# Last expert's bias products moved ahead, and the last layer norm shared by three engines, in a mixture-of-experts layer on one Trainium2 core

## The chip, the core and the metric

The kernel runs on one NeuronCore of a Trainium2 chip. TensorE (PE) multiplies matrices, VectorE (DVE) and ScalarE (ACT) work element by element, GpSimd (POOL) makes a few constants at the start, and SyncE (SP) issues the transfers between HBM and SBUF. Each engine has its own instruction stream; they are ordered by semaphores alone, which the program sets and waits on by hand. The metric is the device time of one execution in microseconds.

## The reference

One encoder layer on 256 tokens of width 1024, all in float32:

```python
def layer_norm(x, g, b):
    mu = jnp.mean(x, axis=-1, keepdims=True)
    var = jnp.mean(jnp.square(x - mu), axis=-1, keepdims=True)
    return (x - mu) * lax.rsqrt(var + LN_EPS) * g + b

def expert_block(e, tok):
    gu = ht_pad[tok] @ w_gu[e] + b_gu[e]
    gate = jnp.minimum(gu[:, :D_FF], SWIGLU_LIMIT)
    up = jnp.clip(gu[:, D_FF:], -SWIGLU_LIMIT, SWIGLU_LIMIT)
    act = (up + 1) * (gate * jax.nn.sigmoid(SWIGLU_ALPHA * gate))
    return act @ w_down[e] + b_down[e]

x = layer_norm(ALPHA * x + hybrid_mixer(x), ln1_g, ln1_b)
h = topk_moe(x)          # 32 experts, each token goes to 4, rows scaled by the gates and summed
x = layer_norm(ALPHA * x + h, ln2_g, ln2_b)
```

Each expert has 1024 x 2048 gate and up weights and 1024 x 1024 down weights. Nearly all of the 436 MB that the kernel reads are these.

## The kernel before

The mixer takes the first 190 us or so. Then the 32 experts follow in 16 pairs. SyncE streams their weights through a ring of 23 slots of SBUF (`arena`), in the order in which TensorE uses them; TensorE frees a slot (`half_free`) and SyncE refills it. Up to 64 tokens (`CAP`) are taken per expert in one round; a branch on the fullest expert (`over`) leads to further rounds or, in this data, straight to `ending()`.

The tokens (`xs`) are two tiles of 128 partitions, t = 0 and 1, and each row of 1024 is handled as two halves of 512 columns, since a PSUM bank holds 512 floats. The sum of `ALPHA * x` and the experts' rows grows in the four banks of `wide`, bank 2t + half. Four more banks, `gate_ps`, `up_ps`, `down_ps` and `turn_ps`, hold an expert's gate part, its up part, its down product and the transposes.

Experts 30 and 31 are handled by `last_pair()` and `ending()` on TensorE. `last_pair` ends with the down product of expert 30 in `down_ps` (function `down`, its closing bias product on L1157), which ScalarE and VectorE copy to SBUF (L714 and L1790, semaphores `ye_ready` and `ye2_ready`), and with four products that add these rows into `wide` (L1277). Then, in `ending()`, `last_half(h, part)` computes half h of expert 31's down product in two parts, each with a quarter of the weights (`w_last`): first, if part is 0, a product that puts the bias into the bank (L1284, bfloat16), then the weights (L1290). h = 0 goes to `down_ps`, h = 1 to `up_ps`. ScalarE copies each half to SBUF (L748), and `last_combine(t, h)` adds it to bank 2t + h of `wide` (L1298).

The second layer norm follows on VectorE: moments of each bank (L1629), the variance (L1632, L1633), a square root on ScalarE (`root`, L670), a reciprocal (`invert`, L1637), and `finish(t)`, which does two instructions for each half: (z - mean) * gain (L1853) and * rstd + shift (L1855). Each finished half raises `normed`, and SyncE writes it out (L543). SyncE goes through the four halves in the order (t, half) = (0,0), (0,1), (1,0), (1,1), and waits for each before it issues its transfer. Gain and shift of the norm are loaded to all partitions behind the last weights (L528, L529, semaphore `ln2_in`).

## Time and profile before

| | us |
|---|---|
| median of 3 runs | 1104.95 |
| lowest and highest of the 3 | 1104.03, 1105.33 |
| the profiled execution, its own time | 1105.42 |
| its span in the trace | 1103.70 |
| TensorE busy | 1047.4 (95%) |
| VectorE busy | 317.9 (29%) |
| ScalarE busy | 102.3 (9%) |
| mean HBM rate | 397 GB/s |

The span runs from the first to the last instruction of the trace; the execution's own time has 1.72 us more around it. A time such as 1080.28 is counted from the start of the span. A busy share says nothing of what bounds a stretch; for that the chain of waits is read, which goes back from the last instruction to whatever released each step. A float32 product stands in the trace as two records of TensorE, so four products are eight records.

### The profile page before, as it was taken

To read this page: it belongs to the slowest core of one execution; us is meant where nothing else is said; L and a number is where in the kernel's file an instruction comes from. 1 tells how busy PE (TensorE), PEld (TensorE's weight loads), DVE (VectorE), ACT (ScalarE), POOL (GpSimd) and SP (SyncE) were. 2 spreads that over 40 slices of the span, in tenths; PEclk is the share of its full clock that TensorE was granted. 3 is DMA by queue.
4 is the path that set the end of the run, shared out by engine and by line. 5 is a ranking of instruction groups with operands and counts; after the bars stand their busy time and mean duration, and the time that the engine had idled before them with its cause. 6 is when DMAs were issued, how large, how long until landed. Compare 5 with 4: busy or idle time off the path is not lost.

```text
span 1103.7 us, 11090 instructions
## 1 busy us (share of the span) xinstructions
PE 1047.4 (95%) x4894; PEld 545.1 (49%) x4894; DVE 317.9 (29%) x540; ACT 102.3 (9%) x168; POOL 5.0 (0%) x17
## 2 busy tenths in 40 slices
PE   9999999999999999999989898989989898989996
PEld 7855445455555556463535444454535252535442
DVE  2898786411212112121212112121111111112023
ACT  0021112110101010000000001010101000000001
POOL 1000000000000000000000000000000000000000
PEclk9999999999999999999999999999999999999998
DMA  9934797899999999999999999999999999999994
GB/s 287 415 129 191 304 422 276 345 428 428 426 433 433 428 430 432 430 428 434 426 435 431 429 428 432 430 430 430 429 433 432 429 430 430 431 430 429 417 421 185
DMA packets 29795, 437.84 MB, mean 397 GB/s; under 512 B 3728, under 2 KB 4304, under 8 KB 6480
## 3 DMA queue, kind: packets, MB, share of 16 engines
q1 hardware_dynamic: 29344, 436.86, 94.0%
q8 instruction: 41, 0.67, 0.2%
q10 hardware_dynamic: 400, 0.23, 0.1%
q14 instruction: 10, 0.08, 0.0%
HBM read 435.80 MB, written 1.05 MB: 396 GB/s over the span
## 4 chain that ended last, share of the span: by engine, by line
PE 53%; DMA 41%; DVE 4%; SPq 1%; issue 1%; ACT 0%; DVEq 0%
DMA arena<-in_w_gu_dram 36%; PE bank L1123 23%; PE bank L883 9%; PE bank L1171 8%; PE wide L1106 4%; PE bank L1098 3%; DMA arena<-in_w_down_dram 3%; DMA arena<-in_w_in_dram 2%; PE bank L805 1%; PE bank L1017 1%; PE bank L1290 1%; PE bank L1136 1%; SPq L428 1%; DVE feat L1790 0%; DVE work L1784 0%
## 5 line engine op out<-in xcount | busy, mean ns | idle before, releaser
L1123 PE MATMUL bank<-arena,feat 128*64 128x512 f32 x2048 | 465.6, 605 | 36.0 <-DMA arena<-in_w_gu_dram 35.3
L1123 PEld LDWEIGHTS bank<-arena,feat 128*64 128x64 f32 x2048 | 214.6, 139 | 265.4 <-issue 165.6
L1770 DVE TENSOR_SCALAR work<-bank 128x512 f32<-128x512 f32 x32 | 22.1, 692 | 420.2 <-PE bank L1123 420.2
L1171 PE MATMUL bank<-arena,work 128*64 128x512 f32 x480 | 106.3, 595 | 4.4 <-DMA arena<-in_w_down_dram 2.4
L1171 PE MATMUL bank<-arena,feat 128*64 128x512 f32 x480 | 108.9, 594 | 0.0
L1790 DVE COPY feat<-bank 64x512 f32<-64x512 f32 x31 | 21.3, 688 | 248.4 <-PE bank L1157 248.4
L1171 PEld LDWEIGHTS bank<-arena,feat 128*64 128x64 f32 x480 | 62.5, 137 | 33.2
L708 ACT ACTIVATE bank<-work 128x512 f32<-128x512 f32 x32 | 19.2, 601 | 551.4 <-DVE work L1770 551.4
L1171 PEld LDWEIGHTS bank<-arena,work 128*64 128x64 f32 x480 | 34.5, 137 | 67.5 <-issue 58.7
L883 PE MATMUL bank<-arena,work 128*128 128x512 f32 x144 | 63.9, 594 | 0.0
L1098 PEld LDWEIGHTS bank<-work,xs 128*128 128x128 f32 x480 | 54.7, 192 | 9.4 <-issue 9.4
L1098 PE MATMUL bank<-work,xs 128*128 128x128 f32 x480 | 57.6, 278 | 0.0
L1106 PE MATMUL wide<-feat,work 128*128 128x512 f32 x120 | 55.5, 605 | 0.0
L805 PE MATMUL bank<-feat,arena 128*128 128x256 f32 x192 | 42.4, 381 | 1.2 <-DMA arena<-in_w_in_dram 1.1
L883 PEld LDWEIGHTS bank<-arena,work 128*128 128x128 f32 x144 | 27.0, 190 | 32.6 <-issue 32.5
L805 PEld LDWEIGHTS bank<-feat,arena 128*128 128x128 f32 x192 | 36.2, 190 | 6.9 <-DMA arena<-in_w_in_dram 2.0
L714 ACT ACTIVATE feat<-bank 64x512 f32<-64x512 f32 x31 | 18.3, 591 | 213.3 <-PE bank L1157 213.3
L1106 PEld LDWEIGHTS wide<-feat,work 128*128 128x128 f32 x120 | 21.6, 190 | 31.7 <-issue 31.7
L1017 PE MATMUL bank<-bias,sel 96*64 96x512 bf16 x128 | 35.1, 386 | 0.0
L883 PE MATMUL bank<-arena 128*128 128x512 f32 x60 | 27.6, 598 | 0.0
L1772 DVE TENSOR_SCALAR work<-bank 128x512 f32<-128x512 f32 x32 | 22.1, 692 | 8.9 <-PE bank L1017 8.9
L1136 PEld LDWEIGHTS bank<-ident,work 128*128 128x128 f32 x128 | 14.6, 141 | 19.7 <-issue 18.1
(195 smaller groups left out, 564.5 us busy)
## 6 DMA issues: line engine op xcount, KB each, us to landing
arena<-in_w_gu_dram SPq DMA_DIRECT2D x42, 4096.0 KB, 44.6
arena<-in_w_down_dram SPq DMA_DIRECT2D x21, 4096.0 KB, 46.5
arena<-in_w_gu_dram SPq DMA_DIRECT2D x40, 1024.0 KB, 24.4
arena<-in_w_gu_dram SPq DMA_DIRECT2D x18, 2048.0 KB, 16.7
arena<-in_w_down_dram SPq DMA_DIRECT2D x9, 2048.0 KB, 18.0
arena<-in_w_down_dram SPq DMA_DIRECT2D x16, 1024.0 KB, 19.2
arena<-in_w_in_dram SPq DMA_DIRECT2D x14, 1024.0 KB, 25.6
arena<-in_w_gu_dram SPq DMA_DIRECT2D x4, 3072.0 KB, 46.7
```

What stands on the lines that cost most here:

```text
L708: act.activation(sig, gate_c, ACT.Sigmoid, scale=SW_ALPHA).then_inc(sig_ready, 1)
L805: mm = pe.matmul(ps[:, i * SEQ:(i + 1) * SEQ], weight(k, i), rhs(k), start=(k == 0), stop=(k == ks - 1))
L883: mm = pe.matmul(ps[:, :], lhs[:, k, :], w[:, k, :], start=(start and k == 0), stop=(k == n - 1), skip_group_check=True)
L1017: return pe.matmul(ps[half * CAP:(half + 1) * CAP, :], select(i, e), bias3[:, col:col + 512], start=start, stop=not start)
L1098: mm = pe.matmul((turn_ps, down_ps)[k // 4][:, (k % 4) * P:(k % 4 + 1) * P], xs[:, t, k * P:(k + 1) * P], pick[:, t, :, :], start=(t == 0) ...
L1106: return pe.matmul(wide[:, 2 * t + half, :], spreadT[:, t, half, :], ye[half], start=False, stop=stop, skip_group_check=True)
L1123: mm = pe.matmul(ps[half * CAP:(half + 1) * CAP, :], xg[:, k, i, :], w[:, col:col + 512], start=(k == 0 and j == 3), stop=(last and j < 3))
L1136: mm = pe.transpose(turn_ps[:, f * P:(f + 1) * P], up_c[:, f * P:(f + 1) * P], ident[:, :])
L1171: mm = pe.matmul(down_ps[part:part + CAP, :], acts[:, k % 4, k // 4, :], w[:, (k % 2) * D + half * 512:(k % 2) * D + (half + 1) * 512], st ...
L1770: dve.tensor_scalar(gate_c, gate_ps[:, :], SW_LIMIT, None, ALU.min).then_inc(gate_clamped, 1)
L1772: dve.tensor_scalar(up_c, up_ps[:, :], -SW_LIMIT, SW_LIMIT, ALU.max, ALU.min).then_inc(up_clamped, 1)
L1790: dve.tensor_copy(ye[1][part, :], down_ps[part, :]).then_inc(ye2_ready, 1)
```

## The change

It has two parts.

First, the two bias products of expert 31 move from `last_half` to a new function `open_last`. `last_pair` calls it behind expert 30's down product and ahead of the wait for expert 30's rows; in the other branch it stands right ahead of `ending()`. Half 0 now goes to `gate_ps` instead of `down_ps`, which still holds expert 30's rows then. The wait for expert 31's activations (`actT_ready`) moves along.

Second, `finish` is gone. VectorE takes both reciprocals, then subtracts the mean and multiplies by the gain for all four halves (`centre`). For three of them, (1,0), (1,1) and (0,0), the second step is done elsewhere: TensorE puts the shift into a free bank, with a product of a column of ones and the shift's row on a single partition, and adds diag(rstd) times the centred half; ScalarE has made diag(rstd) out of the identity matrix (`scale2`) and copies the bank to `xs`. The fourth half, (0,1), is finished by VectorE as before. SyncE writes the three halves out first, and the fourth last.

```diff
+        scale2 = [work[:, t * P:(t + 1) * P] for t in range(NT)]
...
+        norm_ps = ((1, 0, turn_ps), (1, 1, down_ps), (0, 0, gate_ps))
...
-            for t in range(NT):
-                for i, cut in enumerate(halves):
-                    sp.wait_ge(normed, 2 * t + i + 1)
-                    sp.dma_start(out[0, t * P:(t + 1) * P, cut], xs[:, t, cut]).then_inc(out_done, 16)
+            for i, (t, half, _) in enumerate(norm_ps):
+                sp.wait_ge(normed2, i + 1)
+                sp.dma_start(out[0, t * P:(t + 1) * P, halves[half]], xs[:, t, halves[half]]).then_inc(out_done, 16)
+            sp.wait_ge(normed, 1)
+            sp.dma_start(out[0, 0:P, halves[1]], xs[:, 0, halves[1]]).then_inc(out_done, 16)
...
-                for h, ps in enumerate((down_ps, up_ps)):
+                for h, ps in enumerate((gate_ps, up_ps)):
                     act.wait_ge(last_down, h + 1)
                     act.activation(ye_of[h], ps[:, :], ACT.Copy).then_inc(last_rows, 1)
                 root(NT)
                 root(NT + 1)
+                for t in range(NT):
+                    act.wait_ge(inverse, t + 1)
+                    act.activation(scale2[t], ident[:, :], ACT.Copy, scale=rstd[:, t, :]).then_inc(scale_set, 1)
+                for i, (t, half, ps) in enumerate(norm_ps):
+                    act.wait_ge(scaled, i + 1)
+                    act.activation(xs[:, t, halves[half]], ps[:, :], ACT.Copy).then_inc(normed2, 1)
...
                 down(n, 0, n, first, act_of[n], between)
                 pe.wait_ge(spreadT_ready, q + 2)
+                pe.wait_ge(actT_ready, NE)
+                open_last()
                 pe.wait_ge(ye_ready, n + 2)
                 pe.wait_ge(ye2_ready, n + 2)
...
-            def last_half(h, part):
-
-                ps = (down_ps, up_ps)[h]
-                if part == 0:
+            last_ps = (gate_ps, up_ps)
+
+            def open_last():
+
+                for h, ps in enumerate(last_ps):
                     pe.matmul(ps[0:CAP, :], select(1, NE - 1), bias3[:, 2 * D + h * 512:2 * D + (h + 1) * 512],
                               start=True, stop=False, skip_group_check=True)
...
+                pe.wait_ge(ln2_in, 2 * 16)
+                for _, half, ps in norm_ps:
+                    pe.matmul(ps[:, :], unit_col[0:1, 1:2].to_broadcast([1, P]), ln2_shift[0:1, halves[half]],
+                              start=True, stop=False, skip_group_check=True)
+                for i, (t, half, ps) in enumerate(norm_ps):
+                    pe.wait_ge(scale_set, t + 1)
+                    pe.wait_ge(centred, i + 1)
+                    pe.matmul(ps[:, :], scale2[t], xs[:, t, halves[half]], start=False, stop=True,
+                              skip_group_check=True).then_inc(scaled, 1)
...
             for t in range(NT):
-                finish(t)
+                invert(NT + t)
+                dve.sem_inc(inverse, 1)
+            for t, half, _ in norm_ps:
+                centre(t, half).then_inc(centred, 1)
+            then(centre(0, 1))
+            dve.scalar_tensor_tensor(out=xs[:, 0, halves[1]], in0=xs[:, 0, halves[1]], scalar=rstd[:, 0, :],
+                                     in1=ln2_shift[:, halves[1]], op0=ALU.mult, op1=ALU.add).then_inc(normed, 1)
```

TensorE's order around the end of expert 30, before. L1157 is the closing bias product of expert 30, L1277 the products on its rows, L1284 the bias products of expert 31 and L1290 its weights.

```order
1254 L1157 MATMUL bank<-bias,sel 64x512
1255 L1277 MATMUL wide<-feat,arena 128x512 [waits ye2_ready,ye_ready,spreadT_ready]
1256 L1277 MATMUL wide<-feat,arena 128x512 x3
1257 L1320 COMPARE_AND_BRANCH
1258 L1284 MATMUL bank<-bias,sel 64x512 [waits actT_ready]
1259 L1290 MATMUL bank<-arena 64x512 [waits half_full12]
1260 L1290 MATMUL bank<-arena 64x512 x3
1261 L1290 MATMUL bank<-arena 64x512 [waits half_full13]
1262 L1290 MATMUL bank<-arena 64x512 x3
1263 L1284 MATMUL bank<-bias,sel 64x512
1264 L1290 MATMUL bank<-arena 64x512 [waits half_full14]
```

The same place after the change; there L1171 is the closing bias product of expert 30, L1301 the bias products of expert 31, L1293 the products on expert 30's rows and L1311 the weights of expert 31.

```order
1254 L1171 MATMUL bank<-bias,sel 64x512
1255 L1301 MATMUL bank<-bias,sel 64x512 [waits actT_ready,spreadT_ready]
1256 L1301 MATMUL bank<-bias,sel 64x512
1257 L1293 MATMUL wide<-feat,arena 128x512 [waits ye2_ready,ye_ready]
1258 L1293 MATMUL wide<-feat,arena 128x512 x3
1259 L1349 COMPARE_AND_BRANCH
1260 L1311 MATMUL bank<-arena 64x512 [waits half_full12]
1261 L1311 MATMUL bank<-arena 64x512 x3
1262 L1311 MATMUL bank<-arena 64x512 [waits half_full13]
1263 L1311 MATMUL bank<-arena 64x512 x3
1264 L1311 MATMUL bank<-arena 64x512 [waits half_full14]
```

Both bias products now stand ahead of the wait for expert 30's rows, and none between the parts of expert 31. Behind the last combining products (L1298 before, L1319 now) TensorE had nothing left; now it has the shift's products (L1341) and the three scaling products (L1346):

```order
1270 L1319 MATMUL wide<-arena 128x512 [waits last_rows]
1271 L1319 MATMUL wide<-arena 128x512
1272 L1341 MATMUL bank<-arena,unit_col 128x512 [waits ln2_in]
1273 L1341 MATMUL bank<-arena,unit_col 128x512 x2
1274 L1346 MATMUL bank<-xs,work 128x512 [waits centred,scale_set] x3
```

These six products are new work for TensorE; ScalarE gets two activations on the identity and three copies behind its two roots, with no further table load.

VectorE's order from the first reciprocal on, before (L1637 reciprocal, L1853 subtraction and gain, L1855 rstd and shift):

```order
525 L1637 RECIPROCAL rstd<-rstd 128x1 [waits std_ready,ln2_in]
526 L1853 SCALAR_TENSOR_TENSOR xs<-wide,mv,arena 128x512 [waits dve_step]
527 L1855 SCALAR_TENSOR_TENSOR xs<-xs,rstd,arena 128x512 [waits dve_step]
528 L1853 SCALAR_TENSOR_TENSOR xs<-wide,mv,arena 128x512
529 L1855 SCALAR_TENSOR_TENSOR xs<-xs,rstd,arena 128x512 [waits dve_step]
530 L1637 RECIPROCAL rstd<-rstd 128x1 [waits std_ready]
531 L1853 SCALAR_TENSOR_TENSOR xs<-wide,mv,arena 128x512 [waits dve_step]
532 L1855 SCALAR_TENSOR_TENSOR xs<-xs,rstd,arena 128x512 [waits dve_step]
533 L1853 SCALAR_TENSOR_TENSOR xs<-wide,mv,arena 128x512
534 L1855 SCALAR_TENSOR_TENSOR xs<-xs,rstd,arena 128x512 [waits dve_step]
```

And after the change (L1667 reciprocal, L1882 subtraction and gain, L1899 rstd and shift):

```order
525 L1667 RECIPROCAL rstd<-rstd 128x1 [waits std_ready,ln2_in]
526 L1667 RECIPROCAL rstd<-rstd 128x1 [waits dve_step,std_ready]
527 L1882 SCALAR_TENSOR_TENSOR xs<-wide,mv,arena 128x512 [waits dve_step]
528 L1882 SCALAR_TENSOR_TENSOR xs<-wide,mv,arena 128x512 x3
529 L1899 SCALAR_TENSOR_TENSOR xs<-xs,rstd,arena 128x512 [waits dve_step]
```

Five of the eight wide instructions are left on VectorE, and the second reciprocal stands ahead of all of them.

## Rows read from the trace of the kernel before

**Rows 1.** The page: TensorE's granted clock in 40 equal slices of the span

```profile
PEclk9999999999999999999999999999999999999998
```

**Rows 2.** Chain of waits in order of time: start us, us, what, records

```profile
1049.54 27.66 DMA arena<-in_w_down_dram
...
1080.28 1.99 PE wide L1277 x8
1082.26 0.33 PE bank L1284
...
1090.89 1.93 PE wide L1298 x4
```

**Rows 3.** Timeline, TensorE: start us, us, engine, line, tiles, records, [idle before]

```profile
1079.02 0.38 PE L1157 MATMUL bank<-bias,sel 96*64 96x512 bf16 x1
1080.28 1.99 PE L1277 MATMUL wide<-feat,arena 64*128 64x512 f32 x8 [0.88 <-DVE feat L1790]
```

**Rows 4.** Timeline of TensorE, single records around the second bias product

```profile
1085.87 0.38 PE L1284 MATMUL bank<-bias,sel 96*64 96x512 bf16 x1
1086.09 0.59 PE L1290 MATMUL bank<-arena 128*64 128x512 f32 x1
```

**Rows 5.** Issues and landings: expert 31's down weights, then the shift of the norm

```profile
L467 SPq DMA_DIRECT2D arena<-in_w_last_dram x4: 432/2132/6282, 1051.7 to 1060.7; - x4
DMA to landing us min/median/max: 26.1/27.2/30.0
arena<-in_w_last_dram SPq DMA_DIRECT2D x2, 1024.0 KB, 26.3
L529 SPq DMA_DIRECT2D arena<-in_ln_b_dram x1: 2133/2133/2133, 1065.1 to 1065.1; - x1
DMA to landing us min/median/max: 24.5/24.5/24.5
```

**Rows 6.** Timeline of ScalarE and VectorE in the last layer norm

```profile
1090.94 0.60 ACT L748 ACTIVATE arena<-bank 128x512 f32<-128x512 f32 x1 [4.25 <-PE bank L1290]
...
1095.01 0.16 DVE L1637 RECIPROCAL rstd<-rstd 128x1 f32<-128x1 f32 x1
1095.11 0.20 ACT L670 ACTIVATE rstd<-rstd 128x1 f32<-128x1 f32 x1 [0.84 <-DVE rstd L1633]
1095.20 0.75 DVE L1853 SCALAR_TENSOR_TENSOR xs<-wide,mv,arena 128x512 f32<-128x512 f32 x1
1095.99 0.75 DVE L1855 SCALAR_TENSOR_TENSOR xs<-xs,rstd,arena 128x512 f32<-128x512 f32 x1
1096.66 0.74 DVE L1853 SCALAR_TENSOR_TENSOR xs<-wide,mv,arena 128x512 f32<-128x512 f32 x1
```

**Rows 7.** Timeline around a bare increment (L1644); an activation's durations min/median/max ns

```profile
167.69 0.69 DVE L1642 TENSOR_TENSOR xs<-xs,bank 128x512 f32<-128x512 f32 x1 [0.51 <-DVE xs L1649]
168.52 0.69 DVE L1629 BATCH_NORM_STATS2 stats<-xs 128x6 f32<-128x512 f32 x1
...
L694 ACT ACTIVATE feat<-bank,cols x4: 447/457/463, 192.5 to 193.6; 128x128 f32<-128x128 f32 x4
```

**Rows 8.** Timeline of TensorE, three combining records in one row, then the last

```profile
1092.21 1.45 PE L1298 MATMUL wide<-arena 128*128 128x512 f32 x3
1093.07 0.59 PE L1298 MATMUL wide<-arena 128*128 128x512 f32 x1
```

**Rows 9.** SyncE's last issue; then a stretch: engines' busy us, clock, DMA share, GB/s

```profile
1101.31 0.33 SPq L543 DMA_DIRECT2D out_dram<-xs  x1
...
1102.20:1102.40 0.20, 0.00 (x0) 0.00 (x0) 0.00 (x0) 0.00 (x0) 0.00 (x0) 0.50 1.07 410
```

**Rows 10.** Stretch at the clock's fall; a wait for weights; TensorE from 636.0 to 638.4

```profile
1096.00:1096.25 0.25, 0.00 (x0) 0.00 (x0) 0.25 (x1) 0.00 (x0) 0.00 (x0) 0.67 0.12 33
...
635.40 4.85 PE L1123 MATMUL bank<-arena,feat 128*64 128x512 f32 x14 [2.53 <-DMA arena<-in_w_gu_dram]
...
L1123 PE MATMUL bank<-arena,feat 128*64 128x512 f32 x8 | 3.6, 1044 | 2.5 <-DMA arena<-in_w_gu_dram 2.5
```

More of the change, by code:

```diff
@@ L355, in build_layer @@
         moe_done = sem("moe_done")
+        centred = sem("centred")
+        inverse = sem("inverse")
+        scale_set = sem("scale_set")
+        scaled = sem("scaled")
+        normed2 = sem("normed2")
         out_done = sem("out_done")
@@ L1306, in ending @@
             def ending():
-                pe.wait_ge(actT_ready, NE)
                 last_half(0, 0)
@@ L1331, in _ @@
                 pair_again(m + NE // 2, again_spot(2 * m), again_spot(2 * m + 1), False)
+                open_last()
                 ending()
@@ L1848, in last_stats, with centre @@
                 moments(t, half, wide[:, 2 * t + half, :])
-            def finish(t):
-                invert(NT + t)
-                for half, cut in enumerate(halves):
-                    then(dve.scalar_tensor_tensor(out=xs[:, t, cut], in0=wide[:, 2 * t + half, :], scalar=mv[:, t, 0:1],
-                                                  in1=ln2_gain[:, cut], op0=ALU.subtract, op1=ALU.mult))
-                    dve.scalar_tensor_tensor(out=xs[:, t, cut], in0=xs[:, t, cut], scalar=rstd[:, t, :],
-                                             in1=ln2_shift[:, cut], op0=ALU.mult, op1=ALU.add).then_inc(normed, 1)
+            def centre(t, half):
+                return dve.scalar_tensor_tensor(out=xs[:, t, halves[half]], in0=wide[:, 2 * t + half, :],
+                                                scalar=mv[:, t, 0:1], in1=ln2_gain[:, halves[half]],
+                                                op0=ALU.subtract, op1=ALU.mult)
             last_stats(0, 0)
```

2 lines of the change are left out of this document (added).

## The prediction

> **What bounds the kernel now.** The page comes first. TensorE's clock was at its upper level in nearly all of the span, and the last fortieth is the one slice with an 8 [rows 1]. The chain of waits, in order of time, tells the rest. A DMA of down weights, 27.66 us long, hands over to TensorE at 1077.2, and no transfer bounds anything after that: the chain runs through VectorE's rows of expert 30, the four products that spend them (1080.28), one bias product (1082.26), the halves of expert 31, the last combining products (1090.89) [rows 2], and behind them VectorE alone, up to SyncE's last issue at 1101.31 [rows 9]. The change touches only what lies behind 1079.4. So the first 1079 us are the same work in the same order, and the question is what the last 24.3 us of the 1103.70 us span become. I read the timeline of that stretch, then the landings, then the clock. All times below are of the profiled execution of before ("old clock"); the first term is taken off at the end.
>
> **Term A: the two bias products.** Between the closing bias product of expert 30 (1079.02 to 1079.40) and the products on its rows (1080.28) TensorE waits 0.88 us for VectorE [rows 3]. The change puts two bias products there. What one occupies is read from the second one of before: it begins at 1085.87 and the next product at 1086.09, so 0.22 us [rows 4]. Two take 0.43 of the 0.88 us; 0.45 us of cover stays. The new wait ahead of them (expert 31's activations) is for a copy that VectorE issued ahead of the rows that TensorE waits for anyway, and the bank that takes the place of the old one was emptied by ScalarE before that too. If the cover were gone, the products would cost what they cost before, no more. Both disappear from the path behind 1082.26, ahead of the first and of the third quarter of expert 31: 2 x 0.21 = 0.42 us. The chain gives 0.33 us to the first of them [rows 2], so the upper bound is 0.54; the lower is 0.21, since the first begins at a change between differently shaped products and may have been hidden in it. I take 0.42. Does a transfer become late instead? The four quarters of expert 31's weights are issued from 1051.7 to 1060.7; the slowest needs 30.0 us and the last two some 26.3 [rows 5]. The second is issued at 1052.2 and lands by 1082.2, needed at 1083.9 after the shift; the last lands by 1087.3, needed at 1088.5. Margins of 1.7 and 1.2 us against 0.42: no.
>
> **Term B: the normalization's start.** Before, the first subtraction starts at 1095.20, right after the first reciprocal (1095.01) [rows 6]. Now VectorE first takes both reciprocals: the second waits for ScalarE's second root, which ends at 1095.31, so it runs from 1095.35 to 1095.51. Each reciprocal is followed by a bare semaphore increment. Its price is read from the first layer norm: an addition that starts at 167.69 for 0.69 us, then an increment, and the next instruction at 168.52, a gap of 0.14 where others have 0.04 [rows 7]. The first subtraction starts at 1095.65, 0.45 later than before.
>
> **Term C: three halves through TensorE and ScalarE.** Four things per half.
> 1. VectorE: 0.75 us for a subtraction; without a wait between them starts lie 0.67 apart (1095.99 to 1096.66) [rows 6]. First half ready at 1096.40.
> 2. The shift seeds: three fp32 products of 512 columns. Every fp32 product is two records, each 0.43 behind the one before (three records lie within 1.45 us, of which the last is 0.59), so 0.86 us a product; three take 2.57 us. TensorE's last combining record starts at 1093.07 [rows 8], so its array is free at 1093.5 and the seeds end at 1096.07. They are hidden by 0.3 us. Their wait, for the shift row, is free: issued at 1065.1, landed 24.5 us later at 1089.6 [rows 5].
> 3. ScalarE's two scaled identities, 128 columns each. The nearest row is the one with two per-partition operands, 457 ns [rows 7]; with one I take 0.39. The first fits from 1095.35, the second from 1095.74 to 1096.13: ready 0.27 us ahead of the first half.
> 4. Product and copy. From VectorE's end to a product's start there are 0.16 us at 1080.28 [rows 3], and up to 0.38 when nothing could be prepared; the two records last 0.43 + 0.59; ScalarE starts 0.04 behind. That is 1.22 to 1.44; I take 1.33, so ScalarE starts its first copy at 1097.73. The next products are paced by TensorE (0.86) and not by VectorE (0.67) or ScalarE's copy, 0.60 [rows 6]. Third copy: 1099.45 to 1100.05.
>
> VectorE's own half meanwhile: four subtractions from 1095.65, the last ending at 1098.41, and the second step of 0.75 to 1099.20. It is 0.85 us ahead of ScalarE and bounds nothing. Before, VectorE ended 0.03 ahead of the issue at 1101.31. Arithmetic therefore ends 1.23 us earlier.
>
> **Term D: the transfers out.** Before, they are issued as VectorE ends each half, some 1.46 us apart (1095.20 to 1096.66 [rows 6]), and each has the queue to itself; the last is issued at 1101.31 and the span ends at 1103.70, so 2.39 us behind [rows 9]. Now the half of VectorE is the last in SyncE's list though it is ready first, so its transfer is issued right behind the third: one issue of 0.33 plus 0.04. The third's data is then still under way. 256 KB at the 410 GB/s seen at 1102.2 [rows 9] are 0.64 us (0.7 with its edges), of which 0.31 are left over as a wait. The tail from the third's issue becomes 0.37 + 0.31 + 2.39 = 3.07 us, 0.68 longer; 0.37 if the two overlap freely, 0.75 if they don't at all. End: 1100.08 + 3.07 = 1103.15 against 1103.70, so B, C and D together give 0.55 us.
>
> **Sum.** 0.42 + 0.55 = 0.97 us. The profiled execution had 1105.42 us around its span of 1103.70, which would become 1104.45. It lies 0.47 above the median of the three runs, 1104.95, from which I take the same 0.97: **1104.0 us**. Bounds of the terms: gain 0.5 (A 0.21, latency 1.44, D 0.75) to 1.5 (A 0.54, latency 1.22, D 0.37).
>
> **The clock.** Every figure in C is at the upper level of the clock, 2.4 GHz. In the trace of before the granted clock fell to half at 1096.1, 2.5 us behind the last product [rows 10]: the very place where the three products now stand. In the middle of the kernel the same fall is seen where TensorE stood idle 2.53 us for weights, and there a record lasts 1044 ns on average instead of the 0.59 us of a record at the upper level [rows 8, 10]. With the change TensorE is busy with the seeds almost until the first product, so the idle stretch is under 0.5 us; I expect the clock to stay up.
> The Trainium skill (TensorE: Matmul & The Clock Gate, section "What's actually happening") says that the halved clock is the default and that activity releases it. By that rule the trace agrees in both falls, and the clock stays up here if the seeds are activity enough; if they are not, the first rival is what happens.
>
> **Rivals.**
> (1) *The clock falls at the place where it fell before*, since the seeds, products of a single row, don't hold it up. Place: the three products, from 1096.1. Price: the first product's latency +0.87 (0.43 and 0.45), two spacings +0.86 each, together 2.6 us against a gain of 0.97: 1106.6 us, slower than before. It decides from the point where more than about a third of the products' time lies at the lower level. For it: the fall at 1096.1 and the thin seeds. Against: TensorE's gap stays under 0.5 us, and the wait of 0.88 us ahead of 1080.28 was followed by no fall until 1096.1 [rows 3, 10]. 9%.
> (2) *It falls already under the seeds*, which then last 5.1 us and push the products by 2.3 more: about 1108.9. Against: TensorE had no idle stretch over 0.9 us in the 13 us ahead. 2%.
> (3) *The bias products' time isn't regained*, because the last weights come later than in this execution. Needs 1.2 us of delay at the landing without the same delay in expert 30's weights, which bound the path ahead. Then 1104.4. 4%.
> (4) *The change doesn't share the work in time*: ScalarE reloads a table between root and copies. It would put 1.28 us ahead of the scaled identities and nearly cancel the gain. Against: the order of the changed kernel has no table load there, and in the trace of before ScalarE's copies follow the first layer norm's roots without one. Under 1%.
>
> **How the numbers follow.** The forecast's case has 84%. About 0.2% (2.2 us) is what a measurement of this kernel can tell from no change. The whole forecast case, rival 3 and rival 1 lie inside it; only rival 2 and a rival 1 with noise lie beyond: slower 6%. Faster by over 2.2 us needs twice the gain; the execution-to-execution differences of the first 1079 us (the three runs of before differ by 1.3 us) could add that: 9%. Same: 85%. Range: the bounds 1103.45 to 1104.45, widened by 0.5 to 0.8 for those differences: 1102.9 to 1105.2.
>
> **What would show it.** Right: in the changed profile TensorE's wait ahead of expert 30's products holds two bias products and still ends at VectorE's copy; no bias product stands in the halves of expert 31; granted clock 1.00 to the third product; ScalarE's copies start 0.86 us apart; the last two issues of SyncE lie under 0.4 us apart. Wrong: a granted clock of 0.50 under the products (rival 1), a start of the last down quarter that waits for a DMA (rival 3), more than 1.5 us from the end of the first subtraction to the first copy, or a span that changed ahead of 1079 us by more than the end did.

## The result and the profile after

The changed kernel took 1106.27 us (median of 20 runs, 1104.12 to 1108.93); the kernel before, run beside it, 1104.63 us (20 runs, 1103.8 to 1107.0). The ratio is 1.0013 with a 95% interval of [1.0008, 1.0019]: some 1.6 us slower. The interval leaves out 1.0000, so the slowdown is real, but it is smaller than the 0.2% (2.2 us) up to which the prediction had called two kernels the same. The time lies outside the range of the prediction, which had named 1104.0 us (1102.9 to 1105.2).

The profiled execution of the changed kernel took 1106.14 us around a span of 1104.4 us. Its page has nothing to show in the clock's row, where before had an 8 at the end [rows 1]:

```profile
PEclk9999999999999999999999999999999999999999
```

So the rest is read from the last stretch. The chain of waits of the changed kernel, in order of time (start us, us, what, records):

```profile
1075.55 1.94 PE bank L1185 x8
...
1094.47 4.31 PE bank L1346 x6
```

The stretch starts from the last quarter of expert 30's down weights (L1185). In the trace of before that quarter begins at 1077.24, here at 1075.55. The 1.69 us between them fell in the part that both kernels share, where executions of one kernel differ as much: over all the traces of this case the quarter begins between 1075.5 and 1078.0. Two executions are therefore compared from that quarter on. Below, the stretch of an execution is the time from the start of that quarter to the end of its span, and its tail the time from the end of the last arithmetic to the end of the span. Before needs 26.46 us from there to the end of its span, the changed kernel 28.85: 2.4 us more, where 0.97 less was forecast. Adding 1.69 to a time below puts it on the old clock.

The timeline of the changed kernel (start us, us, engine, line, tiles, records, [idle before]) shows where they went:

```profile
1077.32 0.38 PE L1301 MATMUL bank<-bias,sel 96*64 96x512 bf16 x1
1077.33 0.38 PE L1171 MATMUL bank<-bias,sel 96*64 96x512 bf16 x1
1077.54 0.38 PE L1301 MATMUL bank<-bias,sel 96*64 96x512 bf16 x1
1078.58 1.99 PE L1293 MATMUL wide<-feat,arena 64*128 64x512 f32 x8 [0.67 <-DVE feat L1820]
...
1091.50 2.84 PE L1341 MATMUL bank<-arena,unit_col 1*128 1x512 f32 x6
...
1093.57 2.73 DVE L1882 SCALAR_TENSOR_TENSOR xs<-wide,mv,arena 128x512 f32<-128x512 f32 x4 [0.16 <-DVE rstd L1667]
1094.47 4.30 PE L1346 MATMUL bank<-xs,work 128*128 128x512 f32 x6
1095.60 0.60 ACT L764 ACTIVATE xs<-bank 128x512 f32<-128x512 f32 x1 [1.69 <-PE bank L1346]
...
1097.10 0.60 ACT L764 ACTIVATE xs<-bank 128x512 f32<-128x512 f32 x1 [0.90 <-PE bank L1346]
1098.81 0.60 ACT L764 ACTIVATE xs<-bank 128x512 f32<-128x512 f32 x1 [1.11 <-PE bank L1346]
```

The bias products (L1301) stand in the wait for expert 30's rows, which still ends at VectorE's copy [rows 3]. The seeds (L1341) last 2.84 us, near the 2.57 worked out. The first subtraction and the first copy begin on time: the copy at 1095.60 is 1097.29 on the old clock, and the forecast, 1097.73 with term A off, is 1097.31. From there on nothing is on time: the copies lie 1.50 and 1.71 us apart instead of 0.86. Four stretches of the changed kernel (us, busy time of PE, PEld, DVE, ACT, POOL, then granted clock, DMA share, GB/s) tell why:

```profile
1095.00:1095.50 0.50, 0.50 (x3) 0.28 (x2) 0.50 (x1) 0.00 (x0) 0.00 (x0) 1.00 0.00 0
1095.50:1096.00 0.50, 0.50 (x2) 0.09 (x1) 0.50 (x2) 0.40 (x1) 0.00 (x0) 0.65 0.00 0
...
1098.50:1099.00 0.50, 0.27 (x1) 0.00 (x0) 0.00 (x0) 0.20 (x1) 0.00 (x0) 0.50 0.06 16
1099.00:1099.50 0.50, 0.00 (x0) 0.00 (x0) 0.00 (x0) 0.40 (x1) 0.00 (x0) 0.94 0.92 348
```

The clock fell to its lower level, 1.2 GHz, during the second scaling product: rival 1, in its place. The third copy ends at 1099.41, which is 1101.10 on the old clock; the forecast, 1100.05 less term A, was 1099.63. That is 1.47 us.

The second loss is behind the arithmetic. From the third copy's end to the end of the span there are 4.99 us where 3.10 were forecast. First SyncE's issues and their landings before, then those of the changed kernel (three halves, and VectorE's half last); all durations of an issue in ns, min/median/max:

```profile
L543 SPq DMA_DIRECT2D out_dram<-xs x4: 332/338/356, 1096.8 to 1101.3; - x4
DMA to landing us min/median/max: 2.0/2.0/2.0
```

```profile
L549 SPq DMA_DIRECT2D out_dram<-xs x3: 333/356/829, 1096.2 to 1099.4; - x3
DMA to landing us min/median/max: 2.6/2.7/3.5
...
L551 SPq DMA_DIRECT2D out_dram<-xs x1: 803/803/803, 1099.8 to 1099.8; - x1
DMA to landing us min/median/max: 4.2/4.2/4.2
```

Not one transfer lands in the 2.0 us of before, and two issues last over 0.8 us. The view of the DMA queues says what else moved then. The changed kernel, 1096 to 1097.7 and 1100 to 1101 (packets, MB, share of the 16 DMA engines):

```profile
q8 instruction: 1, 0.02, 5.0%
...
q8 instruction: 1, 0.02, 9.7%
```

And the kernel before, 1092 to 1096, with nothing between there and the end:

```profile
q8 instruction: 2, 0.03, 3.7%
```

Two fetches of instructions in each kernel, 0.02 MB each. 5.0% of 16 engines over 1.7 us are 1.36 us of one engine. Before, the second of them ran from 1095.7 to 1097.1; the first half was issued at 1096.8, and its data moved only from 1097.6 on, so nothing met. Now one fetch (1096.8 to 1098.2) lies under the first transfer and one (1100.4 to 1102.0) under the last. The landing events of the trace show what that does. A transfer out is split among the 16 DMA engines: of the first one's 16 parts, 15 had landed by 1098.3, and the last landed at 1099.7. What asks for the fetches is TensorE's sequencer, as far as the runs below can show it. Its jump at the end of the block, over the long other path, in the changed kernel and in the kernel before (ns, from and to us):

```profile
L1349 PEldq COMPARE_BRANCH  x2: 89/1934/3779, 1078.6 to 1095.8; - x2
```

```profile
L1320 PEldq COMPARE_BRANCH  x2: 85/1720/3356, 1080.3 to 1091.6; - x2
```

The first branch of each pair is the test, which isn't taken here and costs 0.09 us. The second is the jump. In before it begins at 1091.6, a row that the prediction had not read; with six more products ahead of it, it begins at 1095.8. It lasts over 3 us in both.

### The profile page after: what moved, and what is told of

Read it like the earlier page. It is cut to its first block, busy times and chain, and to the rows that moved or that the text cites. A ratio compares the mean times of both kernels' runs of the same rounds, so it can differ in the third digit from the quotient of the medians.

```text
span 1104.4 us, 11122 instructions
## 1 busy us (share of the span) xinstructions
PE 1050.6 (95%) x4906; PEld 549.9 (50%) x4906; DVE 315.6 (29%) x537; ACT 104.9 (10%) x173; POOL 5.0 (0%) x17
## 4 chain that ended last, share of the span: by engine, by line
PE 57%; DMA 39%; DVE 3%; issue 0%; ACT 0%; SPq 0%; DVEq 0%
DMA arena<-in_w_gu_dram 36%; PE bank L1137 23%; PE bank L897 8%; PE bank L1185 8%; PE wide L1120 5%; PE bank L819 4%; DMA arena<-in_w_down_dram 3%; PE bank L1112 2%; PE bank L1031 1%; PE bank L1311 1%; PE bank L1150 1%; DMA arena<-in_w_in_dram 1%; DVE feat L1820 0%; PE bank L1346 0%; DVE work L1814 0%
## 5 line engine op out<-in xcount | busy, mean ns | idle before, releaser
L1137 PEld LDWEIGHTS bank<-arena,feat 128*64 128x64 f32 x2048 | 218.4, 139 | 262.0 <-issue 155.6
L1185 PE MATMUL bank<-arena,work 128*64 128x512 f32 x480 | 106.3, 595 | 4.5 <-DMA arena<-in_w_down_dram 2.5
L1185 PE MATMUL bank<-arena,feat 128*64 128x512 f32 x480 | 108.9, 594 | 0.0
L1185 PEld LDWEIGHTS bank<-arena,feat 128*64 128x64 f32 x480 | 62.4, 137 | 33.3
L1185 PEld LDWEIGHTS bank<-arena,work 128*64 128x64 f32 x480 | 34.4, 137 | 67.6 <-issue 58.7
```

What stands on the lines that cost most here:

```text
L1137: mm = pe.matmul(ps[half * CAP:(half + 1) * CAP, :], xg[:, k, i, :], w[:, col:col + 512], start=(k == 0 and j == 3), stop=(last and j < 3))
L1185: mm = pe.matmul(down_ps[part:part + CAP, :], acts[:, k % 4, k // 4, :], w[:, (k % 2) * D + half * 512:(k % 2) * D + (half + 1) * 512], st ...
```

## The experiments

The theory: (a) the clock falls under the scaling products because seeds of a single row don't hold it up; (b) the jump's fetches moved into the transfers out, delay them, and this costs more than the arithmetic gains. The rivals: the second part of the change is slow by itself (its transfers collide with each other), the fall is caused by something else, or the first part costs something.

### The parts, the seeds and the jump by themselves

**bias_only**: the kernel before with the first part alone (`open_last()` behind expert 30, `last_ps = (gate_ps, up_ps)`, nothing of the normalization).

> The kernel before with the first part of the change alone: the two bias products of expert 31 moved ahead of expert 30's rows. The forecast's term A: 0.42 us less from the start of the last down quarter of expert 30 to the last reciprocal, and the time 0.4 us below before. A rival would be that the move upsets TensorE ahead (then the start of the products on expert 30's rows is later than 3.04 us behind the start of that quarter). TensorE leaves its program as early as before, so the transfers out should land 2.0 us after their issue.

Measured: 1103.73 us against 1104.28, ratio 0.9998 [0.9989, 1.0007]. Its chain shows what the times can't resolve:

```profile
1075.54 1.94 PE bank L1171 x8
...
1092.89 0.17 DVE rstd L1644
```

The first reciprocal comes 17.35 us behind the quarter's start, against 17.77 before (1077.24 to 1095.01 [rows 6]): 0.42 us, term A to the hundredth. Its stretch is 26.06 us against 26.46, and its transfers land in 2.0 us. Nothing of the slowdown comes from the first part.

**norm_only**: the second part alone (the bias products stay inside `last_half`, `last_ps = (down_ps, up_ps)`).

> The second part alone: three halves of the last norm through TensorE and ScalarE, the bias products where they were. Theory: this part is what makes the kernel slower. The clock falls under the three products (their six records take 4.3 us instead of 2.7) and the last transfer lands over 3 us after its issue instead of 2.0: some 2 to 2.8 us above before from the last quarter on. Rival (the forecast's own terms B to D): 0.55 us below before.

Measured: 1107.16 against 1104.28, ratio 1.0025 [1.0014, 1.0036]. The loss sits here. The expectation was that the clock would fall, and in its trace it stayed up, the six records of the scaling products taking 2.83 us:

```profile
1096.92 2.83 PE bank L1342 x6
1099.77 0.60 ACT xs L764
```

So the fall isn't there in every execution of the same products. The tail was long nevertheless, 3.93 us behind the third copy, with the branch at 1098.3. The trace's stretch, 26.7 us, is only 0.2 over that of before, so one trace doesn't account for the 2.9 us between the medians.

**seeds_full**: the changed kernel, its seeds with all 128 rows.

```diff
-                    pe.matmul(ps[:, :], unit_col[0:1, 1:2].to_broadcast([1, P]), ln2_shift[0:1, halves[half]],
+                    pe.matmul(ps[:, :], ident[:, :], ln2_shift[:, halves[half]],
                               start=True, stop=False, skip_group_check=True)
```

> The changed kernel, with the three shift products made by the identity matrix and the shift on all 128 partitions instead of one row: same count, same length, same result. Theory 1 (a product of a single row doesn't hold the clock up): granted clock 1.00 until the last of the three scaling products, their six records in 2.7 to 2.8 us instead of 4.3, ScalarE's copies 0.86 us apart, and 1.5 us less than the changed kernel in such an execution. Theory 2 (the fall has another cause, as where the last stretch stands in time): the clock falls in the same place and nothing is gained. Of the transfers: the last still lands over 3 us behind its issue.

Measured: 1106.19, ratio 1.0008 [0.9999, 1.0017]. Its timeline and its three issues:

```profile
1092.79 2.74 PE L1341 MATMUL bank<-arena,ident 128*128 128x512 f32 x6
...
1095.86 2.81 PE L1346 MATMUL bank<-xs,work 128*128 128x512 f32 x6 [0.33 <-DVE xs L1882]
...
L549 SPq DMA_DIRECT2D out_dram<-xs x3: 352/556/1451, 1097.6 to 1100.0; - x3
```

The seeds cost what the thin ones cost, the products run at full clock, and the arithmetic ends 22.37 us behind the quarter's start, where the prediction had 22.39. Still there was no clear gain: an issue lasts 1.45 us, the last transfer lands 4.5 us behind its issue, and the tail is 6.19 us. Of the last transfer's 16 parts 15 had landed by 1103.0; the last landed at 1105.1, behind TensorE's second fetch (1103.1 to 1104.1). In this execution, the slowest of the 11 (1107.31 us), the second cause costs more than the repair of the clock gives back.

**late_exit**: the kernel before, its arithmetic untouched. TensorE, which is idle, only reaches its jump later.

```diff
                 for t in range(NT):
                     last_combine(t, 1)
+                pe.wait_ge(normed, 1)
```

> The kernel before with one more wait: TensorE, which has nothing left to do, waits for VectorE's first finished half before it leaves its last block. Theory of the slow transfers out: the jump over the long other branch makes TensorE fetch instructions by DMA, and each fetch holds one of the 16 DMA engines for over 1 us; before the change the jump stood at 1091.6 and the fetches were over when the first half went out. With the wait the jump stands at about 1096.7, the fetches fall among the transfers, some of these land 3 to 4 us behind their issue instead of 2.0, and the span ends 1 to 1.5 us later, though no arithmetic moves. Rival: the transfers are slow because of ScalarE's writes or of issues back to back; then nothing changes here.

Measured: 1106.48 against 1104.28, ratio 1.0015 [1.0006, 1.0024]: slower, by a wait on an engine that has nothing left to do. Its issues and its branch, then the DMA queues from 1097 to 1098 and from 1101 to 1102:

```profile
L543 SPq DMA_DIRECT2D out_dram<-xs x4: 332/338/352, 1096.9 to 1101.4; - x4
DMA to landing us min/median/max: 2.1/3.0/3.3
...
L1321 PEldq COMPARE_BRANCH  x2: 89/1968/3848, 1080.4 to 1096.9; - x2
...
q8 instruction: 1, 0.02, 9.3%
...
q8 instruction: 1, 0.02, 6.8%
```

The four transfers and their issues are the same, and two fetches lie among them, one of 1.49 us (9.3% of 16) under the first transfer and one of 1.09 us (6.8%) under the last. The landings take 2.1 to 3.3 us instead of 2.0, and the tail from VectorE's end to the end of the span is 3.19 us instead of 2.42. The parts of a transfer show it directly: of the first one's 16, 15 land within 2.0 us of the issue and the last after 3.3. VectorE's arithmetic ends 24.05 us behind the quarter's start, 24.04 before. This shows (b) apart from everything else in the change. The tail explains 0.8 us, less than the 1 to 1.5 expected; the medians differ by 2.2, with an interval of 0.7 to 2.7 us, so the size is known only roughly.

### Moving the jump away; thin products at length

**early_jump**: the changed kernel, TensorE's test put 3 pairs of experts earlier, with the jump into the usual path taken there.

```diff
+SPLIT = 12
...
-            for q in range(NE // 2 - 1):
+            for q in range(SPLIT):
                 pair(q)
...
-            with pe.If(over <= CAP):
-                ending()
-            with pe.Else():
+            with pe.If(over > CAP):
+                rest()
...
+            with pe.Else():
+                rest()
+                ending()
```

> The changed kernel with TensorE's branch moved: it is taken ahead of pair 12 (some 200 us before the end, where TensorE has waits for weights to lose), with the rest of the usual path as the last block, so that no long jump stands at the end. The computation is the same. Theory (fetches behind the jump slow the transfers out): no instruction fetch of TensorE's queue among the transfers, no issue of SyncE over 0.4 us, the last landing at most 2.7 us behind its issue (2.0 plus the queue behind the third), the tail from the third issue back from 4.9 to about 3.1 us; the time 1 to 1.8 us below the changed kernel. Rival (issues back to back, ScalarE's writes): the tail stays at 4 us and more.

Measured: 1106.34 against 1104.65, ratio 1.0012 [1.0003, 1.0021]. Chain, issue, landing and the jump:

```profile
1096.07 4.52 PE bank L1353 x6
...
L550 SPq DMA_DIRECT2D out_dram<-xs x3: 332/343/357, 1098.8 to 1101.2; - x3
DMA to landing us min/median/max: 2.1/2.3/2.4
...
L1356 PEldq COMPARE_BRANCH  x1: 6838/6838/6838, 854.1 to 854.1; - x1
```

No fetch on q8 in the tail, no issue over 0.45 us, landings down to 2.1 to 2.4 us for the three halves and 2.7 for VectorE's, tail 3.49. That is the other half of (b): the delay goes when the fetches go. But the clock fell (4.52 us for six records), and the arithmetic ended 24.06 us behind the quarter, as late as before. The 1 to 1.8 us expected below the changed kernel didn't come: removing one cause alone doesn't pay here either.

**before_early_jump**: the same move on the kernel before, as a control for what an early jump costs.

> The kernel before with the same move of TensorE's branch. Its jump did no harm at the end, since the fetches were over before the first transfer out. Theory: within 0.3 us of before. If it is slower, the early jump itself costs what it costs here, and the version with the change has to be read against this one.

Measured: 1105.4, ratio 1.0005 [0.9996, 1.0014], stretch 26.48 us, landings 2.0. The branch lasts 6.6 us in the middle of the kernel (from 854.2). The stretch from 861 to 864 shows what follows it, in before and in this kernel:

```profile
861.00:864.00 3.00, 3.00 (x16) 1.21 (x14) 0.00 (x0) 0.00 (x0) 0.00 (x0) 1.00 0.99 426
```

```profile
861.00:864.00 3.00, 3.00 (x8) 1.07 (x10) 0.00 (x0) 0.00 (x0) 0.00 (x0) 0.50 0.95 410
```

TensorE comes out of the jump at half its clock and does 8 records where it did 16. In the traces of all five kernels with an early jump the clock falls to its lower level there, from the last microsecond of the jump to 1.4 us behind it, and stays down for 3.4 to 6.9 us. A cost of the order of 0.7 us in the whole time is possible and isn't shown.

**rows1_long** and **rows128_long**: the kernel before with 14 products behind the last combining one, into a bank that nobody reads; once with one row, once with 128.

```diff
+                pe.wait_ge(ln2_in, 2 * 16)
+                for _ in range(14):
+                    pe.matmul(gate_ps[:, :], unit_col[0:1, 1:2].to_broadcast([1, P]), ln2_shift[0:1, 0:512],
+                              start=True, stop=True, skip_group_check=True)
```

> The kernel before, with 14 further products of a single row (the form of the shift's seeds) on TensorE behind the last combining product, into a bank that nobody reads. They fill the 12 us to the end. If products of one row don't hold the clock up, the granted clock falls to half some 2 to 6 us after the last combining product, while they run; if they do, it stays at 1.00 to the end. The transfers out meet TensorE's late fetches or none, so the time itself tells nothing.

> The same with 14 products of 128 rows (identity times the shift on all partitions). Both theories: granted clock 1.00 to the end of the 14 products. A fall here would mean that the cause isn't the single row.

Measured, one run each: 1113.08 and 1107.29 us. rows1_long, its products and three stretches:

```profile
1092.17 16.40 PE L1321 MATMUL bank<-arena,unit_col 1*128 1x512 f32 x25
...
1097.00:1097.50 0.50, 0.50 (x3) 0.26 (x2) 0.50 (x1) 0.00 (x0) 0.00 (x0) 1.00 0.00 0
1097.50:1098.00 0.50, 0.50 (x2) 0.11 (x1) 0.46 (x2) 0.00 (x0) 0.00 (x0) 0.57 0.88 299
...
1105.00:1106.00 1.00, 1.00 (x3) 0.48 (x2) 0.00 (x0) 0.00 (x0) 0.00 (x0) 0.50 0.00 0
```

rows128_long:

```profile
1093.15 12.18 PE L1321 MATMUL bank<-arena,ident 128*128 128x512 f32 x28
...
1103.00:1104.00 1.00, 1.00 (x4) 0.49 (x3) 0.00 (x0) 0.00 (x0) 0.00 (x0) 1.00 0.00 0
```

TensorE's busy column is full in both. Under one-row products the clock fell at 1097.6, with no pause ahead of it, and stayed down to the end; under 128-row products it stayed at 1.00. In one run of each, theory (a) is what these rows show. The fall came 5.3 us behind the last combining product. In before and before_early_jump, where TensorE does nothing at all behind that product, it came 2.4 and 5.3 us behind it: the one-row products put it off no more than idleness did. The Trainium skill (TensorE: Matmul & The Clock Gate, section "What's actually happening") has activity as what releases the clock; with it the trace agrees, provided that a busy record of one row isn't taken for activity, as the prediction took it.

### Both causes removed

**seeds_early**: early_jump and the seeds of seeds_full together.

> The changed kernel with both causes taken away: shift products of 128 rows, and TensorE's branch ahead of pair 12. Theory: clock 1.00 through the three scaling products (six records in 2.8 us), no instruction fetch of TensorE among the transfers, from the end of ScalarE's third copy to the end of the span 3.1 to 3.5 us. From the last down quarter of expert 30 to the end 25.9 to 26.2 us, against 26.5 before and 28.8 with the change: the arithmetic of the forecast. The time 0.4 us below before, less what the early jump costs. Rival: a third cause, then the stretch stays above 27 us.

Measured: 1104.86 against 1104.78, ratio 1.0001 [0.9992, 1.001]; stretch 25.85 us, as expected. The time is level with before, where 0.4 us below had been expected; each repair alone had been 1.7 to 1.9 us above before by medians.

**best12** and **best6**: seeds_early, with ScalarE's own jump turned round in the same way (it falls straight through into its ending), and VectorE's half sent third instead of last; the test at pair 12 or at pair 6 (`SPLIT = 6`).

```diff
             for i, (t, half, _) in enumerate(norm_ps):
+                if i == 2:
+                    sp.wait_ge(normed, 1)
+                    sp.dma_start(out[0, 0:P, halves[1]], xs[:, 0, halves[1]]).then_inc(out_done, 16)
...
-            with act.If(over <= CAP):
-                ending()
-            with act.Else():
+            with act.If(over > CAP):
...
-                ending()
+            ending()
```

> The same, and ScalarE's branch turned round too (its long other path is skipped while it waits, and nothing is jumped at the end), and SyncE sends VectorE's half third instead of last. Theory: the last two transfers are then 0.4 us or more apart with less queue before the last, ScalarE's fetch is gone from the transfers, and the end comes 0.3 to 0.6 us earlier than in the version above: 25.4 to 25.8 us from the last down quarter on, and a time of 1103.7, below both kernels.

> The same with TensorE's branch ahead of pair 6 instead of 12, where more waits for weights lie behind it to lose the 6.8 us of the jump in. Theory: if the early jump costs anything at pair 12 (its control was 0.75 us above before, within the interval), it costs less here; else the same time as the version above.

Measured: 1104.39, ratio 1.0000 [0.9991, 1.0009], and 1105.0, ratio 1.0001 [0.9992, 1.001]. The traces have stretches of 25.34 and 25.33 us, 1.1 shorter than before, and none of it is in the ratios; best12 had been expected at 1103.7 us. The tail fell from 3.48 to 2.98 us. Most of that goes with a fetch of 0.01 MB on q14, among the last transfers in early_jump, seeds_early and split_min: one part of that transfer lands 0.3 to 0.4 us behind the other 15 there, and none does in best12, best6 and split_all, whose tail has no such fetch. Where the jump stands in the middle of the kernel made no difference that these runs can tell.

**after_again**: the changed kernel unaltered, for a second look.

> The changed kernel once more, unaltered, for a second trace of it. Theory: its shift products of one row leave the clock to chance, so the fall may stand under the scaling products again or not; in any case TensorE's fetches lie among the transfers, and from the end of ScalarE's third copy to the end of the span there are 3.9 to 5 us or more, not 3.1.

Measured: 1106.98 us (8 runs, 1105.15 to 1108.8), ratio 1.0023 [1.0012, 1.0033]. In this trace, an execution of 1105.15 us, the clock stayed up:

```profile
1096.07 2.83 PE bank L1346 x6
1098.92 0.60 ACT xs L764
```

Its stretch is 26.15 us against 28.85 in the first trace. Over the four traces with one-row seeds the clock fell under the scaling products in two (after, early_jump) and not in two (after_again, norm_only); over the six with 128-row seeds it never did. By themselves these counts are too few to decide; with rows1_long and rows128_long they point one way. The arithmetic ends 22.4 to 22.8 us behind the quarter without the fall, 23.9 to 24.1 with it.

### The jump kept where it was

**split_min**: the changed kernel with 128-row seeds, and the three scaling products written behind TensorE's whole If/Else, so that the jump is taken ahead of them, as early as in before. **split_all**: the same with ScalarE's branch and SyncE's order as in best12.

```diff
-                for i, (t, half, ps) in enumerate(norm_ps):
-                    pe.wait_ge(scale_set, t + 1)
-                    pe.wait_ge(centred, i + 1)
-                    pe.matmul(ps[:, :], scale2[t], xs[:, t, halves[half]], start=False, stop=True,
-                              skip_group_check=True).then_inc(scaled, 1)
...
             with pe.If(over <= CAP):
                 ending()
             with pe.Else():
...
+            for i, (t, half, ps) in enumerate(norm_ps):
+                pe.wait_ge(scale_set, t + 1)
+                pe.wait_ge(centred, i + 1)
+                pe.matmul(ps[:, :], scale2[t], xs[:, t, halves[half]], start=False, stop=True,
+                          skip_group_check=True).then_inc(scaled, 1)
```

> The changed kernel with two edits: shift products of 128 rows, and the three scaling products written behind TensorE's branch instead of inside both of its paths. The jump then stands right behind the shift products' issue, at about 1091.3 on the clock of the first profile less the bias term, while the scaling products aren't wanted before 1096: its 3.4 to 3.9 us are hidden, as in the kernel before, and nothing is lost 200 us earlier. Theory: TensorE's fetches over before the first transfer out, tail behind ScalarE's third copy 3.5 us at most, 25.8 us from the last down quarter to the end (before 26.5, changed 26.2 to 28.8), and the time 0.6 us below before. Rival: the jump isn't over when the first half is centred; then the first product starts more than 0.4 us behind VectorE's first subtraction.

> The same, with ScalarE's branch turned round and VectorE's half sent third, as in the two versions with a tail of 3.0 us. Theory: 25.3 us from the last down quarter to the end, 1.1 less than before, and since no early jump is left, this time the whole of it shows: 1103.6 us, below both kernels. If the time is again that of before with a stretch of 25.3 us, the early jump wasn't what cost the difference.

Measured: split_min 1104.8, ratio 1.0001 [0.9992, 1.001], so the 0.6 us below before that had been expected didn't come, though its trace has a stretch of 25.9 us and a tail of 3.5; split_all 1103.61 against 1104.2, ratio 0.9992 [0.9982, 1.0002]. split_all, timeline, branch and landings:

```profile
1092.83 2.74 PE L1340 MATMUL bank<-arena,ident 128*128 128x512 f32 x6
...
1095.89 2.81 PE L1361 MATMUL bank<-xs,work 128*128 128x512 f32 x6 [0.33 <-DVE xs L1882]
...
L1343 PEldq COMPARE_BRANCH  x2: 89/1900/3712, 1080.0 to 1091.0; - x2
...
L552 SPq DMA_DIRECT2D out_dram<-xs x3: 343/353/450, 1097.7 to 1099.4; - x3
DMA to landing us min/median/max: 2.1/2.1/2.6
```

In split_all the branch begins at 1091.0 and lasts 3.7 us, to 1094.7, while TensorE's queue still holds the seeds (to 1095.6) and the first product waits for its half anyway (1095.89). It costs nothing, and its fetches are over before the first half goes out. split_all has the lowest median and the lowest ratio to before, 0.6 us below it. The interval goes from 2.0 us faster to 0.2 slower, so a gain over before isn't shown. Against the changed kernel it is 2.7 us faster by medians; the ratios to before, with intervals that end at 1.0002 and begin at 1.0008, don't overlap.

## Why the prediction was wrong

**What bounds the kernel, and what is shared: right.** All that changed lies behind the last quarter of expert 30's down weights, and no transfer of weights became late.

**Term A, 0.42 us: right.** bias_only measures 0.42 us in its trace. Its time (0.55 us less by medians) can't be told from none.

**Term B, +0.45 us: right.** The first subtraction begins at 1093.57, which is 1095.26 on the old clock against 1095.65 less 0.42; the increments cost their 0.1 us.

**Term C: right at the upper clock, wrong on the clock.** Latency (first copy 1097.29 against 1097.31), the hidden seeds, the scaled identities, and the 0.86 us between products hold wherever the clock stays up: seeds_full and five others end the arithmetic within 0.01 of 22.37 us behind the quarter, forecast 22.39. The latency itself was 1.28 us against the 1.33 taken between the bounds. The step that failed is "With the change TensorE is busy with the seeds almost until the first product [...] I expect the clock to stay up". A short idle stretch was read as enough. rows1_long shows a TensorE with no idle stretch losing its clock, and the changed kernel lost it under the second scaling product, for +1.47 us. Rival 1 named the place and was given 9%. Its price of 2.6 us was too high: here the fall began only with the second product, and in early_jump, where it began with the first, the clock was back at its upper level at 1099.5, in time for the third, and the arithmetic ended 1.69 us late. Two traces of four had the fall, so 9% was too little.

**Term D: wrong.** "The tail from the third's issue becomes 0.37 + 0.31 + 2.39 = 3.07 us" sized the transfers against each other and took 2.39 us for the landing from a trace in which nothing else was moving. From the third copy on it came out 1.9 us longer, and where the clock hadn't fallen 0.7 to 0.8 longer (after_again, norm_only) or 3.1 longer (seeds_full). The working counted what the change adds to each queue, and not what TensorE's program does *behind* its last product. The row of the branch (3.36 us at 1091.6) and the two packets on q8 that start between 1092 and 1096 were there to be read in the trace of before. What the transfers cost each other was undersized too, though by less: with TensorE's fetches gone (early_jump, seeds_early, split_min) the tail is 3.5 us, 0.4 over the forecast, and with the better order and ScalarE's branch turned round 2.96 to 2.98.

**The sum.** The smallest gain that the terms allow adds up to 0.58 us and not to the 0.5 of the prediction, which changes nothing. Two steps failed: the clock under the scaling products, and a landing sized as if nothing else moved. In the first trace they add up: -0.97 + 1.47 + 1.89 = +2.4 us, the measured difference of the two stretches. Without the fall (after_again) the same kernel's stretch is 0.3 us shorter than that of before. The medians say +1.6 to +2.2; how many of those executions lost the clock can't be counted: their mean granted clocks scatter between 0.987 and 0.994, a fall of 3.4 us in 1104 moves the mean by 0.0015, and the traces of before, the changed kernel and norm_only hold three to six other such falls each, between 570 and 995 us. The two traces without a fall (1105.15 and 1106.03 us) are among the two fastest runs of their kernels, but seeds_full, whose trace has none either, is as slow as the changed kernel by its median (1106.19 us), and its profiled execution had a tail of 6.19 us. So the medians can't be divided between the two causes.

**What stays open.** That q8 is TensorE's is inferred, from its fetches moving with TensorE's jump in every kernel here; that q14 is ScalarE's, from its late fetch going where ScalarE's branch was turned round. Why two issues of SyncE lasted 0.8 us in the changed kernel and one 1.45 in seeds_full isn't known: in late_exit, with two such fetches, none is over 0.36. Whether the 6 us jump in the middle of best12 and best6, with the halved clock behind it, takes back their 1.1 us isn't settled: before_early_jump allows it, and split_all, without such a jump and with the same stretch, has a ratio of 0.9992 against their 1.0000 and 1.0001, but the intervals overlap. ScalarE's branch and SyncE's order have not been tried apart. norm_only's median, 2.9 us above before, is more than its one trace explains.

## What to carry to other kernels

Read what stands behind an engine's last instruction as well: a taken jump over a long block brings instruction fetches with it, and work added ahead of the jump pushes them on to whatever is moving then. Short late work belongs behind the branch, so that the jump is taken in a wait that exists anyway: in split_min and split_all the fetches were over before the first transfer. And fill a wait of TensorE with products of many rows where one-row products would do the arithmetic just as well: they cost the same time, and they held the clock in all seven traces that had them.

## What the runs showed of the hardware

- **A taken jump of TensorE's sequencer to a far place lasts 3.4 to 3.9 us at the kernel's end**, and 5.9 to 6.8 us in the middle of it, where TensorE's granted clock falls to 0.50 for 3.4 to 6.9 us at its end or behind it; one that isn't taken lasts 0.09. The Trainium skill (Runtime: NRT & Kernel Launch, section "Instruction fetch mechanics") says that instructions are refilled in blocks of 16 KiB through a DMA queue of the engine, and that a taken branch out of what is loaded has to fetch its target first; the trace agrees, with packets of 0.02 MB on q8 beside each such jump.
- **One fetch of 0.02 MB at the kernel's end holds one DMA engine for 0.9 to 1.6 us, and a 256 KB transfer that meets it lands late**: 2.8 and 3.3 us behind its issue instead of 2.0 in late_exit, up to 4.5 in seeds_full, since it is complete only when its slowest part is (15 of 16 parts within 2.0 us, the last after 3.3).
- **One-row fp32 products last as long as 128-row ones** (six records in 2.84 and 2.74 us), **and didn't hold the clock**: in rows1_long it fell to 0.50 under them and stayed there.
- **The same instructions can keep or lose the clock from one execution to the next.** A single trace of such a place is one draw: norm_only's would have cleared the seeds, the first one of the changed kernel condemns them.
